# Folding the pooling matrices into their projection, x rows queued first, two group norms moved, in an eight-core decoder block

**Profiler page.** How to read it: one execution, slowest core, us unless ns; L and a number is a source line. 1 busy time by engine, 2 the same in 40 slices (tenths; PEclk the granted TensorE clock), 3 DMA queues, 4 the chain that set the end, 5 groups by cost and what they waited for, 6 DMA issues and landing times.

```text
span 1951.8 us, 28878 instructions; the slowest of 8 cores (1949.2 to 1951.8 us)
## 1 busy us (share of the span) xinstructions
PE 1896.2 (97%) x9760; PEld 908.8 (47%) x9760; DVE 852.3 (44%) x1557; ACT 715.1 (37%) x1277; POOL 594.3 (30%) x741
## 2 busy tenths in 40 slices
PE   4999899999999999999999999999999999999998
PEld 1455444444445544444444554444444454444443
DVE  3444463343634346234464435523465444543225
ACT  2456424123345633312244661422224466141112
POOL 0237523111023842311104574122101466321220
PEclk8999999999999999999999999999999999999999
DMA  9452565444636256446373435644456234553532
GB/s 201 91 97 49 105 151 87 71 105 84 153 74 109 44 130 136 78 68 130 62 176 65 76 66 130 130 87 81 103 109 141 44 65 87 123 102 57 87 65 86
DMA packets 33835, 190.61 MB, mean 98 GB/s; under 512 B 3744, under 2 KB 4000, under 8 KB 17312
## 3 DMA queue, kind: packets, MB, share of 16 engines
q0 software_dynamic: 18576, 134.36, 40.7%
q1 hardware_dynamic: 15120, 54.43, 8.4%
HBM read 306.34 MB, written 16.78 MB: 166 GB/s over the span
## 4 chain that ended last, share of the span: by engine, by line
PE 89%; POOL 4%; DMA 2%; issue 2%; ACT 2%; DVE 1%; SPq 0%; POOLq 0%; DVEq 0%; ACTq 0%
PE ps L350 85%; DMA gx<-x 2%; PE ps L356 2%; POOL ptmp L902 2%; ACT ps L580 1%; POOL pbf L907 1%; PE ps L412 1%; PE ps L413 1%; POOL ptmp L906 1%; POOL stat L889 1%; PE ps L425 1%; PE ps L383 0%; PE ps L392 0%; DVE xn L698 0%; PE ps L400 0%
## 5 line engine op out<-in xcount | busy, mean ns | idle before, releaser
L350 PE MATMUL ps<-ring,hT 128*128 128x512 bf16 x2048 | 462.4, 382 | 1.8 <-DMA ring<-wall 1.6
L350 PE MATMUL ps<-ring,mem 128*128 128x512 bf16 x2048 | 447.4, 379 | 0.0
L350 PE MATMUL ps<-sgh,ring 128*128 128x512 bf16 x2048 | 445.3, 379 | 0.0
L654 ACT ACTIVATE scr<-ps 128x512 f32<-128x512 f32 x256 | 153.0, 598 | 461.2 <-PE ps L350 461.2
L718 DVE TENSOR_TENSOR gx<-ps,gx 128x512 f32<-128x512 f32 x320 | 220.3, 690 | 218.2 <-PE ps L350 218.1
L350 PEld LDWEIGHTS ps<-sgh,ring 128*128 128x128 bf16 x2048 | 199.8, 98 | 238.1
L350 PEld LDWEIGHTS ps<-ring,mem 128*128 128x128 bf16 x2048 | 199.5, 98 | 236.7
L350 PE MATMUL ps<-hT,ring 128*128 128x512 bf16 x1280 | 303.2, 380 | 6.2 <-ACT gx L635 5.4
L350 PEld LDWEIGHTS ps<-ring,hT 128*128 128x128 bf16 x2048 | 198.6, 99 | 228.4 <-issue 8.4
L931 POOL DMA_DIRECT2D ring<-wall x128 | 73.3, 573 | 696.7 <-PE ps L350 665.8
L847 DVE TENSOR_TENSOR mem<-scr 128x512 bf16<-128x512 f32 x128 | 88.6, 692 | 350.8 <-ACT scr L654 350.8
(11 more groups left out here) (79 smaller groups left out, 1539.4 us busy)
## 6 DMA issues: line engine op xcount, KB each, us to landing
ring<-wall POOLq DMA_DIRECT2D x128, 1024.0 KB, 10.3
gx<-x SPq DMA_DIRECT2D x40, 512.0 KB, 7.6
out<-gx SPq DMA_DIRECT2D x32, 512.0 KB, 2.8
vzx<-x SPq DMA_DIRECT2D x24, 512.0 KB, 7.8
cst<-ang SPq DMA_DIRECT2D x4, 512.0 KB, 3.4
rows<-rows SPq DMA_DIRECT2D x3, 512.0 KB, 14.5
cbs<-cb SPq DMA_DIRECT2D x1, 288.0 KB, 4.4
pwb<-pw POOLq DMA_DIRECT2D x1, 128.0 KB, 31.2
```

The costliest lines, as they stand in the source:

```text
L350: ins = pe.matmul(out, lhsT=lhsT, rhs=rhs, start=i == 0, stop=i == len(pairs) - 1)
L654: act.activation(out=scr[:, (n % 4) * 512:(n % 4 + 1) * 512], in_=bank("up", s, u, half, n)[:], func=AF.Relu).then_inc(free("up", s, u, ha ...
```

**Timings so far.**

- time, median of 3 runs: 2087.87 us (1955.1 to 2281.36)
- the profiled execution: its own time: 1953.49 us
- its span, slowest core (all cores): 1951.8 us (1949.2 to 1951.8)
- granted TensorE clock, all cores: 0.995 to 0.997
- TensorE busy: 1896.2 us, 97%
- VectorE, ScalarE, GpSimd busy: 852.3, 715.1, 594.3 us

**Task.**

```python
h = rmsnorm(x, ln_mix)
z = h @ w_in                       # q|k|v|g|pool channels|two branch gates
q, k = rotary(q), rotary(k)
ret = retention_chunkwise(q, k, v) # 4 heads, chunks of 128, carried state
ret_n = group_norm(ret) * gn_gain
y_ret = (silu(g) * ret_n) @ w_ret_up
p = sliding means of windows 2/4/8/16 of the pool channels, minus the token
y_pool = ((p @ pool_w[g]) * pool_scale) @ w_pool_up      # 4 groups of 128
x = x + (sigmoid(gA) * y_ret + sigmoid(gB) * y_pool) @ w_o
x = x + square(relu(rmsnorm(x) @ w_up)) @ w_down
out = rmsnorm(x)
```

**Modification.** The product with the four pooling matrices and the channel scale is taken once into the pool projection: 8 matmuls in the first tile, written over the chunk in the ring and stored to DRAM, from where later tiles load it in bf16. The yp product of every tile goes. The x rows of the first tile are queued ahead of everything on their queue, weight chunk 0 without a wait, chunk 1 after the seventh x block, chunks 2 and 3 after all eight have been taken up. The first rmsnorm's root moves from ScalarE (Sqrt) and VectorE (reciprocal) to GpSimd (`pow`), in all tiles, and half of the first tile's norms are woven between its first products. `group_norm` 6 stands one step earlier on ScalarE, and on GpSimd `group_rstd` 5 and the loads of chunks 12 and 14 stand at other places. The core of the diff:

```diff
                 n += 1
-                if kind == "ga" and i == 3:
-                    big("yp", s, half, cb)
+                if s == 0 and kind == "ga" and i == 3:
+                    big("fold", cb, half)
         for half in range(2):
...
     pw_d = nc.dram_tensor("pw", [128, 512], F32, kind="ExternalInput").ap()
+    wpf_d = nc.dram_tensor("wpf", [128, 4096], BF16, kind="Internal").ap()
     out_d = nc.dram_tensor("out", [SEQ, D], F32, kind="ExternalOutput").ap()
...
         s_init = sem("s_init")
+        s_pwb = sem("s_pwb")
+        st_fold = sem("st_fold")
         s_sg = sem("s_sg")
...
         g_pool = cf[:, 164:168]
+        pwf = ptmp[0][:, 0:512]
         invcnt = cf[:, 176:240].rearrange("p (g j) -> p g j", g=4)
...
 
+        def folded(g, i):
+            return ring[C_POOL % NRING][:, g * 1024 + i * 512:g * 1024 + (i + 1) * 512]
+
         def x_block(s, tb):
...
 
-            sp.dma_start(out=cf[:], in_=cf_d).then_inc(l_cf, 16)
-            sp.dma_start(out=cbt[:], in_=cb_d).then_inc(l_cb, 16)
             for tb in range(NTB):
-                if tb == 4:
-                    sp.wait_ge(l_x0[3], 16)
                 sp.dma_start(out=xr[tb], in_=x_block(0, tb)).then_inc(l_x0[tb], 16)
+                if tb == 0:
+                    sp.dma_start(out=cf[:], in_=cf_d).then_inc(l_cf, 16)
+                    sp.dma_start(out=cbt[:], in_=cb_d).then_inc(l_cb, 16)
             load_row(0)
...
                         load_next_x(s + 1, tb)
+                if s == 0:
+                    sp.wait_ge(*free("fold", 3, 0))
+                    sp.wait_ge(*free("fold", 3, 1))
+                    sp.dma_start(out=wpf_d, in_=ring[C_POOL % NRING][:]).then_inc(st_fold, 16)
                 load_residual(s, 0)
...
                         if s == 0 and i == 0:
-                            for b in range(4) if tb == 0 else (tb + 3,) if tb <= 4 else ():
+                            for b in (0, 1) if tb == 0 else (tb + 1,) if tb < NTB - 1 else ():
                                 norm1T(0, b)
...
                         n += 1
-                        if kind == "ga" and i == 3:
-                            pb = claim("yp", s, half, cb)
-                            if s == 0:
-                                pe.wait_ge(l_pw, 16)
-                            pe.wait_ge(s_pbf, 8 * s + 4 * half + cb + 1)
-                            gemm(pb[:], [(pwb[:, cb, :], pbf[:, cb, half * HT:(half + 1) * HT])], full("yp", s, half, cb)[0])
+                        if s == 0 and kind == "ga" and i == 3:
+
+                            wpool = weights(0, C_POOL)
+                            pb = claim("fold", cb, half)
+                            pe.wait_ge(s_pwb, 1)
+                            gemm(pb[:], [(pwb[:, cb, :], wpool[:, cb, half * 512:(half + 1) * 512])], full("fold", cb, half)[0])
                 wret = [weights(s, C_RET0)]
...
                         pe.wait_ge(*free("gt", s, tb))
-                    for g in range(4):
-                        pe.wait_ge(*free("yp", s, half, g))
+                    pe.wait_ge(s_pbf, 8 * s + 4 * half + 4)
+                    if s == 0:
+                        pe.wait_ge(*free("fold", 3, 0))
+                        pe.wait_ge(*free("fold", 3, 1))
                     for cb in range(8):
...
                     act.wait_ge(*full("n1", s, tb - 2))
-                rms_of(0, NTB * s + tb + 1, tb, x_src(s, tb), s_sq1, s_rms1)
+                act.activation(out=xn[tb % 2][:], in_=x_src(s, tb), func=AF.Square, accum_out=ssq[0][:, tb:tb + 1]).then_inc(s_sq1, 1)
 
...
                         group_norm(s, i - 2)
+                elif kind == "kv0" and i == NTB - 1:
+                    group_norm(s, NTB - 2)
                 elif kind == "kv1":
-                    if i == NTB - 1:
-                        group_norm(s, NTB - 2)
                     state_copy(s, i)
...
 
-            act.wait_ge(s_init, 4)
+            act.wait_ge(s_init, 5)
             act.wait_ge(l_cf, 16)
...
                 if s == 0:
-                    for tb in range(NTB):
+                    for tb in range(4):
                         norm1_a(0, tb)
...
                         n = 16 * s + 8 * i + tb
+                        if s == 0 and i == 0 and 1 <= tb <= 4:
+                            norm1_a(0, tb + 3)
                         if n >= 4:
...
                         n += 1
-                        if kind == "ga" and i == 3:
-                            evict(pbf[:, cb, half * HT:(half + 1) * HT], bank("yp", s, half, cb)[:], "yp", s, half, cb, gain=g_pool[:, cb:cb + 1])
+                        if s == 0 and kind == "ga" and i == 3 and half == 0:
+                            evict(folded(cb, 0), bank("fold", cb, 0)[:], "fold", cb, 0)
                 step(s, *STEPS[n])
...
                 n = NTB * s + tb + 1
-                dve.wait_ge(s_rms1, n)
-                dve.reciprocal(out=inv[0][:, tb:tb + 1], in_=rms[0][:, tb:tb + 1]).then_inc(s_inv1, 1)
                 dve.wait_ge(s_inv1, n)
...
                         gate_gain(s, i, tb)
+                if s == 0:
+                    dve.wait_ge(l_pw, 16)
+                    for g in range(4):
+                        ins = dve.tensor_scalar(out=pwb[:, g, :], in0=pwf[:, g * 128:(g + 1) * 128], scalar1=g_pool[:, g:g + 1], scalar2=None,
+                                                op0=ALU.mult)
+                    ins.then_inc(s_pwb, 1)
                 for tb in range(NTB):
...
                         n += 1
+                        if s == 0 and kind == "ga" and i == 3 and half == 1:
+                            dve.wait_ge(*full("fold", cb, 1))
+                            dve.tensor_copy(out=folded(cb, 1), in_=bank("fold", cb, 1)[:]).then_inc(free("fold", cb, 1)[0], 1)
                 for half in range(2):
...
 
+            def norm1_rstd(s, tb):
+                n = NTB * s + tb + 1
+                pool.wait_ge(s_sq1, n)
+                pool.tensor_scalar(out=rms[0][:, tb:tb + 1], in0=ssq[0][:, tb:tb + 1], scalar1=1.0 / D, scalar2=EPS, op0=ALU.mult,
+                                   op1=ALU.add).then_inc(s_rms1, 1)
+                pool.wait_ge(s_rms1, n)
+                pool.tensor_tensor(out=inv[0][:, tb:tb + 1], in0=rms[0][:, tb:tb + 1], in1=mhalf, op=ALU.pow).then_inc(s_inv1, 1)
+
             def pooling(s, half, g):
...
                         pool.wait_ge(*full(*last_group(p - NRING)))
-                    pool.dma_start(out=ring[p % NRING][:], in_=wall_d[p % NCH]).then_inc(l_ring[p % NRING], 16)
-
-            pool.wait_ge(l_x0[0], 16)
+                    if p == C_POOL + NRING:
+                        pool.wait_ge(st_fold, 16)
+                    src = wpf_d if p > NCH and p % NCH == C_POOL else wall_d[p % NCH]
+                    pool.dma_start(out=ring[p % NRING][:], in_=src).then_inc(l_ring[p % NRING], 16)
+
             load(0, 0)
-            pool.wait_ge(l_x0[3], 16)
-            load(0, 1, 2, 3)
-            pool.dma_start(out=pwb[:].rearrange("p g d -> p (g d)"), in_=pw_d).then_inc(l_pw, 16)
+            pool.wait_ge(s_init, 5)
+            for tb in range(NTB):
+                if tb == 6:
+                    pool.wait_ge(l_x0[6], 16)
+                    load(0, 1)
+                norm1_rstd(0, tb)
+            load(0, 2, 3)
+            pool.dma_start(out=pwf, in_=pw_d).then_inc(l_pw, 16)
             load(0, 4)
             pool.wait_ge(l_cf, 16)
-            pool.wait_ge(s_init, 5)
             for s in range(NT):
...
                 pooling(s, 0, 3)
-                load(s, 13)
+                load(s, 12, 13)
                 pooling(s, 1, 0)
...
                 pooling(s, 1, 1)
-                load(s, 12)
+                group_rstd(s, 5)
                 pooling(s, 1, 2)
-                group_rstd(s, 5)
+                load(s, 14)
                 pooling(s, 1, 3)
-                load(s, 14)
                 group_rstd(s, 6)
+                group_rstd(s, 7)
                 load(s, 15)
-                group_rstd(s, 7)
                 for half in range(2):
...
                     if kind == "dn":
+                        if s < NT - 1 and u in (1, 2):
+                            for tb in range(4 * u - 4, 4 * u):
+                                norm1_rstd(s + 1, tb)
                         load(s, c, c + 1)
...
     rows = np.ascontiguousarray(np.broadcast_to(np.concatenate([f32(gn_gain)[0], f32(ln_mlp)[0], f32(ln_final)])[None, :], (128, 3 * D)))
-    pw = np.ascontiguousarray(f32(pool_w)[0].transpose(1, 0, 2)).reshape(128, 512)
+    pw = np.ascontiguousarray(f32(pool_w)[0].transpose(2, 0, 1)).reshape(128, 512)

```

**Effect.** The changed kernel takes 1945.7 us against 1955.5 us (medians of six executions each). It is faster, by half of what was forecast (1935 us). The ratios of the experiments are to the kernel before as timed beside each of them, 1953.2 to 1953.5 us.

What follows compares the result with a forecast made beforehand. The prediction took TensorE, busy for 97% of the span, to bound the kernel. Its sum was 1954 - 12 (start) - 5 (fewer products) - 2 (waits) = 1935 us, with a range of 1920 to 1952 us.

Steps and rivals of the forecast that it cites:

- everything else, forecast to bring 7 us: The terms of the sum besides the start: 5 us for fewer TensorE products and 2 us for waits.
- The start, forecast 12 us: First tile's start: x blocks queued first with chunk 0 alone beside them cut TensorE's idling; 12 us of a possible 14.
- The prediction misread one line: At the start, it took 49.7 us as where the first product of the second gate half starts.
- the last x block at 27 to 30 us: At the start, estimated arrival of the last x block, from about 5 MB and 196 GB/s.
- a low clock for the first products: At the start, first products run at the lower clock; one reason to count 12 us of 14.
- The fear that chunks 2 and 3 come late: At the start, held-back weight chunks 2 and 3 land late; one reason to count 12 us of 14.
- 24 products fewer give 5.2 us: On TensorE, 32 pooling products go and 8 fold products come; at 0.217 us each, 5.2 us saved.
- The waits, forecast 2 us better: TensorE's yp wait goes, 4 us at best; state copy and gate eviction waits may change by 3 us; 2 us counted.
- The counter-case: GpSimd's pooling and group statistics, or late chunks at the start, hold TensorE 25 us more: near 1960 us; slower 0.03.
- The 1% forecast: Whole kernel: 1935 us, 1% less; within 2% 0.92, faster by over 2% 0.05.

**Why the prediction was right in direction and half wrong in size.**

**The main cause.** The kernel went from 1955.5 to 1945.7 us, ratio 0.9953. The start of the kernel brings 15 to 16 us, and everything else, forecast to bring 7 us, takes 7.5 us back: with the changed start alone the kernel took 1938.2 us, with the whole change 1945.7 us. The fold's saving was not lost in the fold's arithmetic. It was lost in waits at the end of each tile's retention and in the half clock behind them, because TensorE did not set the pace there. In the changed kernel the pace was set by a chain that runs through all engines: GpSimd's last pooling, then the root of the group norm of chunk 6 (the last but one), ScalarE's normalisation, VectorE's swish, and the output bank that TensorE needs. With that root moved ahead of the last pooling, one line, the changed kernel fell from 1945.7 to 1929.1 us.

**The start, forecast 12 us, measured 15.** The mechanism was right in what it rests on: x had been held to 42.3 us, with three weight chunks beside its last four blocks, and now holds the path to 17.3 us. How the gain splits between the queue order, the held chunks and the norms woven between the products is open. The prediction misread one line: the run of products at 49.7 us starts with the fifth block of the first gate half, and the second half began at about 56.7 us; the sum does not use it. Two things were priced too low. I put the last x block at 27 to 30 us and thought that it would hold TensorE; all blocks had landed by about 27 us, and ScalarE took the last one up at 33.1 us without a wait. And I expected a low clock for the first products. Only the first group of eight ran at half clock (3.57 us), the second took 2.10 us and from the third on each took 1.89 us, with no long gap between the groups; before, three of the first groups took 3.5 to 3.6 us. The fear that chunks 2 and 3 come late was unfounded: TensorE was busy for 19.8 us of 40 to 60 us, with the DMA engines fully taken.

**The step that failed: 24 products fewer give 5.2 us.** The work did go, but time on a busy engine was taken for time on the path. TensorE's waits before, in each tile, had been about 1 us for a gate eviction (2.3 us in tile 1), 1.6 us for the state copy and 1.0 us for the copied yp (the pooled groups times their pooling matrices). They were not three costs to be removed one by one: each stood behind ScalarE's normalisation of one of the last three chunks. In the changed kernel the saving turned into waiting. On the cores whose clock held, tile 2 took 475.1 us, as with yp and the start alone (475.2 us): 1.7 us fewer products, and 5.8 to 5.9 us of waits where there had been 4.1 us. On the other six cores the clock fell behind the longest wait and tile 2 took 477.1 us. With the fold but with the norms and loads in the order of before, the waits of tile 2 hardly grew (4.3 us on the slowest core), and there it was the clock alone that took the saving: where it held, a later tile was 1.4 to 2.3 us shorter than with yp, and where it fell, not more than 0.6 us. Only when two links of the chain were out of TensorE's way (the root of chunk 6 ahead of the last pooling, the swish of chunk 7 behind two mixes) was the fold worth 5.7 us, 1917.2 against 1922.9 us. That it comes so near the forecast 5.2 us is in part luck: 2.1 us in each later tile instead of 1.7, less 0.5 us in tile 1.

**The waits, forecast 2 us better.** I had allowed the waits in that stretch to grow or shrink by 3 us, and put 2 us into the sum without working it out. The runs show no such gain. The moved norms and loads together change nothing (1946.2 us with them undone, 1945.7 us with them), but by two effects that cancel: tile 1 is 6.0 us shorter with them, the later tiles up to 2 us longer. The earlier load of chunk 12 explains 3.5 us of the 6.0, a wait that went; the moves were not tried one by one. The part not foreseen is the clock. TensorE's longest wait in a later tile grew to 3.8 us, and after it eight products took 3.59 us instead of 1.89 us on the slowest core. With the start alone changed, where no wait of tile 2 was over 1.6 us, no core had such a group there.

**The fold's own cost in tile 1, not forecast.** The last fold product is copied by VectorE behind the swish of the last chunk, and TensorE waits 5.1 us for it before the retention projection, which does not even read it. With the copy moved ahead of the swish the kernel took 1939.1 us instead of 1945.7 us, and tile 1 477.6 us instead of 483.0.

**The counter-case** named the right engine (GpSimd, with its pooling and group statistics in one line), but as a risk of 25 us that would turn the sign. In the changed kernel its order cost 16.6 us. The order of before had about as much in it: the kernel with the changed start alone went from 1938.2 to 1922.7 us when the norms of chunks 5 and 6 and the loads were moved together. How much of that is due to GpSimd was not tried; the trace of the kernel before shows ScalarE idle for the root of chunk 5 (1.6 us) and of chunk 7 (1.7 us), and not for that of chunk 6. The 1% forecast assumed that none of this stood between TensorE's work and the end.

The page "Perfetto Trace Analysis" of the Trainium skill says, under "Identifying the Most-Contended Engine", to optimise the most-contended engine first, and for TensorE to judge by its FLOPs and its weight loads and not by the busy time of its matmuls. By either share that is TensorE here (matmuls 97% busy, weight loads 47%, VectorE 44%), and taking 5 us of work from it won nothing in the changed kernel. What its section "Optimization Strategy" adds, to look at the gaps of that engine and make what they wait for start sooner, is what the trace bears out: moving one root gave 16.6 us.

**What to carry to other kernels.**

Before you count removed work as saved time, look at what the busy engine waits for just behind the place where the work goes. If it waits there in every round, even for only 1 us, another chain may set the pace, and the saving can turn into a longer wait, or into a stretch at half clock behind a wait that grew by less than half a microsecond. Compare the cores too: the same wait may cost one core its clock and not another. Follow that chain back to an engine whose program has a short, urgent operation behind a long one that nobody needs yet, and swap the two first; here the removal paid in full only after that.

**What the runs showed of the hardware.**

- On the slowest core of the changed kernel a wait of TensorE of 2.5 us in tile 1 and one of 3.8 us in tile 2 were both followed by products at 1.2 GHz (mean granted clock 0.72 in 199 to 205 and in 678 to 690 us); the kernel before had the same in tile 1 behind a wait of 2.3 us (eight products in 2.74 us), and the fold in the order of before had it in tile 2 behind 2.0 us (3.21 us). The length of the wait does not decide it: on core 5 of that last kernel the same wait of 2.0 us, and on core 3 of the changed kernel one of 3.85 us, were followed by groups of 1.89 us.
- What half clock cost can be read off. From the first retention product of chunk 7 to the end of the eight products behind it the slowest core of the changed kernel took 5.1, 5.9 and 4.3 us in tiles 2 to 4 (in tile 3 with the transposes behind them), and the kernel with the root of chunk 6 moved ahead 2.6, 3.0 and 2.6 us: 7 us together. In the same two kernels the waits for the output bank fell by 14.1 us (16.8 to 2.7), and those for VectorE's mix rose by 4.5 us (0.4 to 4.9). The three add up to the 16.6 us that the moved root gave back, with small differences in tile 1 left out.
- GpSimd's `pow` on 128 x 4 elements takes 1.04 us, where a multiplication on the same elements takes 0.2 us; one root with its four operations takes about 2 us from start to end (678.3 to 680.3 us), against some 7.5 us for the last pooling.
- In the changed kernel the DMA engines moved 229 to 369 GB/s between 14 and 20 us, and mostly 84 to 218 GB/s between 5 and 14 us, when weight chunk 0 (landed 14.4 us after its issue) was in the mix; whether the chunk is the reason was not tried. The small constants (288 KB) queued behind the first x block landed after 14.2 us instead of 4.4 us and held TensorE's first transpose to 16.5 us. They did not hold the path: the second transpose had to wait for the second x block until 20.6 us.
